# State-space input tables on GpSimd during the feed-forward stage, and the first state-space tile inside the u jobs

## What was changed

GpSimd makes the bp tables of all eight tiles at the start of the feed-forward stage and stores them to memory; ScalarE waits for the last of them before its ninth pair of up jobs, whose results overwrite their place. VectorE makes BB and the reversed powers in the output projection of block one (parts 6 and 7 of its parameter work). BB and the bp tables are loaded again during the u jobs, the bp tables into two buffers. `states_in` of tile 0 runs ahead of the last u job, VectorE's `states` of tile 0 during it. The second half of US is loaded after the kernel of tile 2, and each bp load stands ahead of the cp load of its round. Cut to its core:

```diff
+def t_u(m):
+    return T_U + m if m < DT - 1 else T_SSM + 1
+
+
 def t_zs(m):
-    return T_SSM + 2 + 3 * m if m else T_SSM
+    return T_SSM + 2 + 3 * m
 
 
 def t_turned(m):
 
-    return T_SSM + 3 * m if m else T_SSM + 1
+    return T_SSM + 3 * m if m else T_SSM - 1
...
+                if m == 0:
+                    sp.dma_start(BM[:], bmat).then_inc(mat_landed, 16)
...
             def load_bp(m):
-                sp.wait_ge(bq_stored[m % 2], 32 * ((m + 1) // 2))
-                sp.wait_ge(bt_turned, m)
-                for x, dst in enumerate((BPR, BPI)):
-                    sp.dma_start(dst[:].rearrange("p a j q -> p (a j q)"), bp_dram[m, x]).then_inc(bp_landed, 16)
+                for x, dst in enumerate((BPR[m % 2], BPI[m % 2])):
+                    sp.dma_start(dst[:].rearrange("p a j q -> p (a j q)"), bp_dram[m, x]).then_inc(bp_landed[m % 2], 16)
...
-            for x in range(2):
-                sp.wait_ge(cq_stored[x], 16 * DT)
-            for m in range(2):
-                load_cp(m)
+                if m == 4:
+                    sp.wait_ge(bb_stored, 32)
+                    for x, dst in enumerate((BBR, BBI)):
+                        sp.dma_start(dst[:].rearrange("p a q -> p (a q)"), bb_dram[x]).then_inc(bb_landed, 16)
+                if m in (5, 6):
+                    sp.wait_ge(bq_stored[0], 16 * DT)
+                    sp.wait_ge(bq_stored[1], 16 * DT)
+                    sp.wait_ge(cq_stored[0], 16 * DT)
+                    sp.wait_ge(cq_stored[1], 16 * DT)
+                    load_bp(m - 5)
+                    load_cp(m - 5)
...
             for k in range(4):
                 load_one(N_SSM + k)
-                store_u(4 + k)
                 if k == 0:
                     load_us(0)
-            load_us(1)
+                store_u(4 + k)
...
-            load_bp(1)
             load_kernel(0)
             for m in range(DT):
                 if N_SSM + 4 + m < N_ATT:
                     load_one(N_SSM + 4 + m)
+                if m + 2 < DT:
+                    sp.wait_ge(bt_turned, m + 1)
+                    load_bp(m + 2)
                 if m >= 1 and m + 1 < DT:
                     sp.wait_ge(y_done, m)
                     load_cp(m + 1)
-                if m + 2 < DT:
-                    load_bp(m + 2)
                 if m + 1 < DT:
                     load_kernel(m + 1)
+                if m == 1:
+                    load_us(1)
...
+            for m in range(DT - 1):
+                job2(N_U + m, t_u(m), X2H, X2L, xl_ready if m == 0 else None, 2 * DT)
...
+            states_in(0)
+            job2(N_U + DT - 1, t_u(DT - 1), X2H, X2L)
             for m in range(DT):
                 job2(N_SSM + m, t_zs(m), X2H, X2L)
-                if m == 0:
-                    states_in(0)
-                else:
+                if m:
                     turn_y(m - 1)
                 if m + 1 < DT:
                     states_in(m + 1)
...
-            repeat(act, FT, 2, up)
+            repeat(act, BQ_ALIVE, 2, up)
+            act.wait_ge(bq_ready, DT)
+            for k in range(2):
+                act.wait_ge(bq_stored[k], 16 * DT)
+            act.wait_ge(bb_stored, 32)
+            repeat(act, FT - BQ_ALIVE, 2, lambda i: up(i + BQ_ALIVE))
...
+            for m in range(DT):
+                if m == DT - 1:
+                    kernel_out(0)
+                split_hi(N_U + 3 + m)
...
+                if part == 6:
+                    dve.wait_ge(mat_landed, 16)
+                    wide = [P, PAIRS, GP]
+                    frb, fib = FR[:].unsqueeze(2).to_broadcast(wide), FI[:].unsqueeze(2).to_broadcast(wide)
+                    cmul(BQ[0][:], BQ[1][:], frb, fib, BM[:, 0], BM[:, 1], C1[:], C2[:])
+                    dve.nop().then_inc(bb_made, 1)
+                if part == 7:
+                    for j in range(SUB):
+                        dve.tensor_copy(RVR[:, :, j], PWR[:, :, SUB - 1 - j])
+                        ins = dve.tensor_copy(RVI[:, :, j], PWI[:, :, SUB - 1 - j])
+                    ins.then_inc(pow_ready, 1)
...
-            def inputs(m):
-
-                ps = slice(PT_ * m, PT_ * (m + 1))
-                w = [P, PT_, SUB, GP]
-                rr, ri = (x[:, ps].unsqueeze(3).to_broadcast(w) for x in (RVR, RVI))
-                bbr, bbi = (x[:, ps].unsqueeze(2).to_broadcast(w) for x in (BBR, BBI))
-                k1, k2 = (x[:].rearrange("p (a j) q -> p a j q", a=PT_) for x in (C1, C2))
-                o_r, o_i = (BQR[m % 2], BQI[m % 2]) if m else (BPR, BPI)
-                if m >= 3:
-                    dve.wait_ge(bq_stored[m % 2], 32 * ((m - 1) // 2))
-                mul(k1, bbr, rr)
-                mul(k2, bbi, ri)
-                add(o_r[:], k1, k2, ALU.subtract)
-                mul(k1, bbr, ri)
-                mul(k2, bbi, rr)
-                dve.tensor_tensor(o_i[:], k1, k2, ALU.add).then_inc(bq_ready, 1)
-                dve.wait_ge(bq_ready, m + 1)
...
+                if m == DT - 2:
+                    states(0)
+            for m in range(DT):
                 split_lo(N_SSM + m + 3)
-                if m == 0:
-                    states(0)
...
+            pool.wait_ge(bb_made, 1)
+            for x in range(2):
+                pool.dma_start(bb_dram[x], BQ[x][:].rearrange("p a q -> p (a q)")).then_inc(bb_stored, 16)
+
+            def inputs(m):
+
+                ps = slice(PT_ * m, PT_ * (m + 1))
+                w = [P, PT_, SUB, GP]
+                rr, ri = (x[:, ps].unsqueeze(3).to_broadcast(w) for x in (RVR, RVI))
+                bbr, bbi = (x[:, ps].unsqueeze(2).to_broadcast(w) for x in BQ)
+                k1, k2 = (x[:].rearrange("p (a j) q -> p a j q", a=PT_) for x in (C1, C2))
+                if m >= 2:
+                    pool.wait_ge(bq_stored[m % 2], 32 * (m // 2))
+                link(tt(k1, bbr, rr))
+                link(tt(k2, bbi, ri))
+                link(tt(BQR[m % 2][:], k1, k2, ALU.subtract))
+                pool.dma_start(bp_dram[m, 0], BQR[m % 2][:].rearrange("p a j q -> p (a j q)")).then_inc(bq_stored[m % 2], 16)
+                link(tt(k1, bbr, ri))
+                link(tt(k2, bbi, rr))
+                tt(BQI[m % 2][:], k1, k2, ALU.add).then_inc(bq_ready, 1)
+                pool.wait_ge(bq_ready, m + 1)
+                pool.dma_start(bp_dram[m, 1], BQI[m % 2][:].rearrange("p a j q -> p (a j q)")).then_inc(bq_stored[m % 2], 16)
+
+            for m in range(DT):
+                inputs(m)
...
+            pool.wait_ge(h_ready, 2 * DT)
+            pool.memset(TK[0][:], 0.0).then_inc(tk_zeroed, 1)
+            for k in range(2):
+                pool.wait_ge(u_stored[k], 16 * DT // 2)
+            pool.memset(TK[1][:], 0.0).then_inc(tk_zeroed, 1)
```

More of the change, by code:

```diff
@@ L350, in build @@
         TS = place("TS", [P, 2, 4 * PAIRS])
+        BM = place("BM", [P, 2, PAIRS, GP])
+        C1 = place("C1", [P, PAIRS, GP])
+        C2 = place("C2", [P, PAIRS, GP])
+        BQ = [place(f"BQ{x}", [P, PAIRS, GP]) for x in range(2)]
+        place, _ = places(U[5], U[3] + FT * SEQ * 4)
+        RVR = place("RVR", [P, PAIRS, SUB])
+        RVI = place("RVI", [P, PAIRS, SUB])
+        BQR = [place(f"BQR{k}", [P, PT_, SUB, GP]) for k in range(2)]
+        BQI = [place(f"BQI{k}", [P, PT_, SUB, GP]) for k in range(2)]
+        BQ_ALIVE = (U[4] - U[3]) // (SEQ * 4)
+        assert BQ_ALIVE == 8
         place, _ = places(M1 + 8480, M1 + 8480 + 4 * L1)
@@ L368, in build @@
         BBI = place("BBI", [P, PAIRS, GP])
[L369 to L373, removed]
         YT = place("YT", [P, SUB, PT_, GP])
@@ L378, in build @@
         GS = place("GS", [GP, GT * P])
-        BQR = [place(f"BQR{k}", [P, PT_, SUB, GP]) for k in range(2)]
-        BQI = [place(f"BQI{k}", [P, PT_, SUB, GP]) for k in range(2)]
+        BPR = [BPR, place("BPR1", [P, PT_, SUB, GP])]
+        BPI = [BPI, place("BPI1", [P, PT_, SUB, GP])]
         place, at7 = places(M1, M2)
@@ L423, in build @@
         cp_dram = nc.dram_tensor("cp_dram", (DT, 2, P, PT_ * (SUB + 1) * GP), F32).ap()
+        bb_dram = nc.dram_tensor("bb_dram", (2, P, PAIRS * GP), F32).ap()
         bp_dram = nc.dram_tensor("bp_dram", (DT, 2, P, PT_ * SUB * GP), F32).ap()
@@ L523, in build @@
         bq_ready = sem("bq_ready")
+        bb_made = sem("bb_made")
+        bb_stored = sem("bb_stored")
+        bb_landed = sem("bb_landed")
         bq_stored = [sem(f"bq_stored{k}") for k in range(2)]
-        bp_landed = sem("bp_landed")
+        bp_landed = [sem(f"bp_landed{k}") for k in range(2)]
         dd_ready = sem("dd_ready")
@@ L656, in _ @@
             sp.dma_start(res_dram, H[:].rearrange("p (m t) -> p m t", m=DT)[:, :, META:]).then_inc(res_saved, 16)
-            sp.dma_start(BM[:], bmat).then_inc(mat_landed, 16)
             def load_cp(m):
@@ L1041, in _ @@
                 sum_squares2(Q_PRE2 + m, m == 0, m == DT - 1)
-            for m in range(DT):
-                job2(N_U + m, T_U + m, X2H, X2L, xl_ready if m == 0 else None, 2 * DT)
```

(50 more changed lines are left out.)

## What the kernel has to compute

```python
h = h + rms_norm(conv_gated_mlp(rms_norm(h, ...), ...), ...)      # end of block one
u_s, z_s, q_lat, kv_lat, ... = split(norm(h) @ w_in_2)            # block two
abar = exp((a_re + i a_im) * dt);  bbar = (abar - 1) / a * b      # per group and state
s_t  = abar * s_(t-1) + bbar @ u_t                                # scan over positions
y    = Re(c @ s_t) + d * u_t
y_s  = glu(gelu(y)) * silu(z_s) ...
```

## The kernel as it stood

| what | value |
|---|---|
| median of 3 runs | 1920.56 us (1919.16 to 1924.77) |
| profiled execution, its own time | 1920.75 us |
| span of the profile | 1919.0 us |
| TensorE busy | 1790.4 us, 93% |
| VectorE busy | 1071.2 us, 56% |
| GpSimd busy | 204.4 us, 11% |
| feed-forward up stage, 770 to 1012 us | TensorE busy all 242 us, GpSimd 37.6 us |
| u jobs to end of the last tile, 1168 to 1349 us | the stretch of the change |

### One profiled run, no edit

How to read it: one execution, slowest core, us unless ns; L and a number is a source line. 1 busy time by engine, 2 the same in 40 slices (tenths; PEclk the granted TensorE clock), 3 DMA queues, 4 the chain that set the end, 5 groups by cost and what they waited for, 6 DMA issues and landing times.

```text
span 1919.0 us, 31049 instructions
## 1 busy us (share of the span) xinstructions
PE 1790.4 (93%) x11869; PEld 1579.1 (82%) x11869; DVE 1071.2 (56%) x1612; ACT 902.8 (47%) x1190; POOL 204.4 (11%) x362
## 2 busy tenths in 40 slices
PE   5899999999999996999999987799899999899996
PEld 4899999999999995999998855688677777788884
DVE  4455555556333358555544348886567677645443
ACT  4566766676533344333332232255455655633332
POOL 0011111011000010800005740100000000000001
PEclk8999999999999998999999999899999999999998
DMA  3222222222122252322224414944111211233322
GB/s 116 87 77 67 66 87 66 77 87 78 62 92 89 96 163 70 100 87 91 95 95 133 143 68 170 217 140 123 56 50 61 78 65 55 77 99 103 133 95 97
DMA packets 71441, 182.81 MB, mean 95 GB/s; under 512 B 22916, under 2 KB 23108, under 8 KB 71240
## 3 DMA queue, kind: packets, MB, share of 16 engines
q1 hardware_dynamic: 68824, 172.89, 28.8%
q0 software_dynamic: 2544, 8.91, 1.3%
HBM read 162.62 MB, written 16.80 MB: 93 GB/s over the span
## 4 chain that ended last, share of the span: by engine, by line
PE 63%; DVE 15%; ACT 8%; issue 7%; DMA 4%; SPq 2%; POOL 1%; ACTq 0%; DVEq 0%
PE J L796 24%; PE J L1035 14%; PE J L808 6%; PE J L1006 6%; DMA WR<-weights 3%; DVE WL L1742 2%; PE J L1205 2%; PE J L1156 1%; POOL E L2421 1%; ACT E L1355 1%; ACT E L1351 1%; PE J L1072 1%; PE Z L882 1%; SPq L709 1%; DVE MX L2296 1%
## 5 line engine op out<-in xcount | busy, mean ns | idle before, releaser
L1742 DVE TENSOR_TENSOR WL<-WR,WH 128x1024 fp32r<-128x1024 f32 x271 | 343.8, 1269 | 292.1 <-ACT WH L1284 282.4
L1284 ACT ACTIVATE WH<-WR 128x1024 fp32r<-128x1024 f32 x271 | 285.5, 1054 | 229.3 <-DMA WR<-weights 101.3
L796 PE MATMUL J<-XH,WH 128*128 128x264 f32 (+1 forms) x1376 | 286.1, 289 | 26.6 <-DVE XL L1746 18.8
L796 PE MATMUL J<-XH,WL 128*128 128x264 f32 (+1 forms) x1376 | 280.9, 286 | 0.0
L796 PE MATMUL J<-XL,WH 128*128 128x264 f32 (+1 forms) x1376 | 280.9, 286 | 0.0
L796 PEld LDWEIGHTS J<-XH,WH 128*128 128x128 f32 x1376 | 217.2, 191 | 33.0 <-issue 20.3
L796 PEld LDWEIGHTS J<-XL,WH 128*128 128x128 f32 x1376 | 215.9, 191 | 0.0
L796 PEld LDWEIGHTS J<-XH,WL 128*128 128x128 f32 x1376 | 215.2, 191 | 0.0
L2421 POOL TENSOR_SCALAR_AFFINE_SELECT E<-E 128x128 f32<-128x128 f32 (+1 forms) x160 | 52.5, 365 | 446.3 <-DVE E L1814 238.8
L1035 PE MATMUL J<-X2H,WH 128*128 128x512 f32 x168 | 71.2, 424 | 15.7 <-DVE X2L L2116 9.2
L2439 POOL TENSOR_TENSOR SA<-SQ 128x512 f32<-128x512 f32 (+1 forms) x3 | 3.9, 1298 | 703.8 <-ACT SQ L1528 513.5
(11 more groups left out here) (451 smaller groups left out, 4224.8 us busy)
## 6 DMA issues: line engine op xcount, KB each, us to landing
WR<-weights SPq DMA_DIRECT2D x271, 512.0 KB, 3.5
cp_dram<-CQR POOLq DMA_DIRECT2D x8, 288.0 KB, 2.5
cp_dram<-CQI POOLq DMA_DIRECT2D x8, 288.0 KB, 2.4
CPR<-cp_dram SPq DMA_DIRECT2D x8, 288.0 KB, 4.0
CPI<-cp_dram SPq DMA_DIRECT2D x8, 288.0 KB, 4.2
X<-tokens SPq DMA_DIRECT2D x4, 528.0 KB, 5.2
H<-tokens SPq DMA_DIRECT2D x8, 264.0 KB, 4.0
res_dram<-H SPq DMA_DIRECT2D x1, 2048.0 KB, 8.0
```

The costliest lines, as they stand in the source:

```text
L796: mm = pe.matmul(o[:, 512 * h:512 * h + half], ws[:, s, w], xs[:, a:a + half], start=(k == 0 and i == 0), stop=(k == 7 and i == 2))
L1284: act.activation(WH[:, n % SPLIT, :], WR[:, n % RAW, :], ACT.Copy).then_inc(w_hi, 1)
L1742: dve.tensor_tensor(WL[:, n % SPLIT, :], WR[:, n % RAW, :], WH[:, n % SPLIT, :].bitcast(F32), ALU.subtract).then_inc(w_lo, 1)
```

## Measured

The kernel needs nearly the same time, 0.4% more.

| what | before | after |
|---|---|---|
| median (range) | 1919.8 us (1918.87 to 1924.77, 6 runs) | 1930.25 us (1924.47 to 1933.53, 6 runs) |
| ratio, 95% interval | | 1.004 (1.0025 to 1.0055) |
| span of the profiled execution | 1919.0 us | 1931.8 us |
| TensorE busy | 1790.4 us | 1789.5 us |

The kernel became slower, by 0.25 to 0.55%; the two medians differ by 10.5 us, 0.54%, at the upper end of that. TensorE does the same work; what changed is where it waits and at which clock. The profiled execution of the changed kernel, 1933.53 us, is the longest of its six, so its gaps are somewhat larger than a typical run's.

A forecast was written before the change was run, and what follows sets the result against it. It took TensorE as the bound where the change acts, held up by three gaps; 16 us gained less 15.5 us lost (US half 10, bp loads 4, copies 1.5) is nearly nothing, so 1919 us, range 1908 to 1928.

The forecast's parts named there:

- 14 us for both orders: SyncE's queue in the tile loop: about 10 us for the second US half and 4 us for the bp loads.
- The gain: In and behind the u jobs: closing the gaps saves at most 18 us, less about 2 us, so 16 us.
- the three gaps: TensorE waits: 7.5 us for tile 1's bp table, 6.5 us in two u-result buffer waits; 3.9 us more lost to clock.
- a deduction: In the u jobs: about 2 us off for copying the last buffer and the turned u, awaited by tile 0's state inputs.
- The US half: Between tile 2's kernel and tile 3's cp tables: 5.78 us issue, 2 us transfers, 2 us clock, about 10 us.
- The bp loads: Ahead of cp in SyncE's queue: 0.32 us issue per transfer plus bytes, 1 us in each of four tiles, 4 us.
- The copies ahead of the norm: After the output projection: sixteen small copies ahead of the norm add some 1.5 us.
- The sum: Whole kernel: 16 us gained less 15.5 us lost, nearly nothing; within 0.3% given 0.45, faster 0.33.
- the strongest way to the other side: Tile loop: second US half and bp loads delay several tiles, each with a clock drop, 1929 us; slower had chance 0.22.

## Afterwards

### Why the prediction was wrong

The main cause of the slowdown is the new order of the loads in SyncE's queue. The second half of the turned u (US), eight loads, was put ahead of the cp table (the output products) of tile 3, and the bp loads (the input products) ahead of the cp load in every round; TensorE waits for those cp tables, 21.1 us in all where it waited 1.3 us before. With both orders put back and all the rest of the change kept, the kernel took 1914.82 us against 1922.61 us for the kernel before in the same comparison, a ratio of 0.9959 (0.9944 to 0.9974), where the change as made gave 1.004 (1.0025 to 1.0055). Each order put back alone brought about half of that: 0.9997 for the US half, 0.9999 for the bp loads.

The prediction saw this wait coming and sized it too small: 14 us for both orders, where seven tiles took 25.4 us longer. That sum is the step that failed. Two of its terms were mis-sized, the bytes of the US half and the bp loads.

- **The gain.** The prediction said that the three gaps in and behind the u jobs would close, worth 16 us after a deduction. This held: to the end of tile 0 the changed kernel's profiled execution, the slowest of its six, gained 12.8 us, and three kernels that differ from it only in later loads gained 17.7 to 18.6 us in the same stretch. What varies is the wait in the middle of the u jobs for the copy of a u result, for which the prediction had taken off 2 us: 4.5 us in the one and 1.3 to 2.3 us in the others. In the one the copy stands behind a weight that landed late, and around the wait the granted clock was 0.69.
- **The US half.** The prediction counted 5.78 us of issue time, 2 us for the transfers and 2 us for the clock. The transfers were mis-sized. The wait for the cp table of tile 3 was 13.23 us. With the half behind cp it was 2.96 us; with the half issued by GpSimd's queue, which took the issue off SyncE and left the bytes, it was 8.81 us. So the bytes cost 5.5 to 5.9 us and not 2. Eight short loads in its place, issue with 1/32 of the bytes, made the wait 7.78 us, so issue cost 4.4 to 4.8 us, a little under the term. These are one execution each. The remaining 2.96 us, with neither, had no term for this tile. The clock behind the 13.2 us gap was 0.73 over 10.03 busy us, 2.7 us, near the term. The tile took 30.0 us instead of 14.3: 15.8 us against the 10 us predicted. Put behind cp, the half made the tile loop 10.2 us shorter, all of it wait and none of it clock; that this is near the predicted 10 us is chance, since the prediction compared with the kernel before, where the half was loaded during the u jobs, and behind cp it still costs time (the last point of this list).
- **The bp loads.** The prediction gave them 1 us in each of four tiles, for their issue and their bytes. In the profiled execution the tiles other than that of the US half lost 9.7 us together. Putting the bp loads behind cp again, alone, brought those tiles down by 8.1 us, the whole tile loop by 10.6 us, and the time by 0.0041 of the kernel, about 8 us; the term should have been twice as large or more. As a wait it was near: the four waits fell by 4.9 us. What had no term here is the clock: behind two of those waits, of 2.02 and 2.74 us, the granted clock was 0.90 and 0.88, and TensorE was busy 15.8 us in each of these two tiles where the same work took 14.2 us with the bp loads behind cp and the clock at 1.00. The prediction had counted a clock drop only behind the long gap.
- **The copies ahead of the norm** were put at 1.5 us. The copies took that, but the norm began 2.4 us later; the making of BB, ahead of the last weight splits before them, is the likely rest.
- **The sum.** With 12.8 us of gain, 15.8 and 9.7 us in the tiles and 2.4 us ahead of the feed-forward stage, the last tile ends 15 us later than before; by the end of the span 12.8 us are left of it in the profiled execution. Where the later 2.2 us were won back was not sought. The prediction named the outcome, several tiles delayed with a clock drop and 1929 us, as the strongest way to the other side, but gave a slower kernel a chance of 0.22 only.
- **Still open.** With both orders put back the tiles still took 10.6 us longer than before: TensorE was idle 6.3 us more, and its 4.2 us more of busy time are lower clock. Most of it, 6.9 us, is in the tile behind the US half, which holds a wait of 4.3 us for the cp table of tile 4; so the half costs time at both places in the loop at which SyncE loaded it, and no better place was tried.

### What to carry to other kernels

Where several loads share a queue, put first the one for which an engine will wait soonest, and price what stands ahead of it three times: the time in which the queue issues it, the time in which its bytes hold the DMA engines, and the clock that TensorE loses behind the wait, which here fell behind waits of 2 us too. Moving the load to another engine's queue saved the first price only. Before filling a queue on whose loads an engine already waits (0.7 us at the longest here), find the stretch in which that queue itself waits.

### What the runs showed of the hardware

What loads cost the one behind them in a queue has two parts of similar size here. TensorE's wait for a 288 KB table was 2.96 us with nothing ahead of it but the other loads and the store of its round, 7.78 us with the issue of eight loads ahead of it and 1/32 of their bytes, 8.81 us with their 1 MB of bytes issued from another queue, and 13.23 us with both, one execution each.

TensorE's granted clock fell behind short waits, but not behind each: in the changed kernel it was 0.90 and 0.88 in the stretches behind waits of 2.02 and 2.74 us, and 1.00 behind another wait of 2.02 us and one of 1.12 us.

VectorE slows down while GpSimd makes the tables, in the feed-forward up stage, and it costs the kernel nothing here. VectorE's groups, 771 to 859 us, first of the kernel before, then of the changed one (busy us, mean ns of one):

```profile
L1742 DVE TENSOR_TENSOR WL<-WR,WH 128x1024 fp32r<-128x1024 f32 x16 | 19.7, 1231 | 2.1 <-ACT WH L1284 0.5
L1910 DVE TENSOR_SCALAR CV<-PP,PRM 128x512 f32<-128x512 f32 x7 | 3.4, 487 | 19.6 <-ACT PP L1499 19.6
L2071 DVE TENSOR_TENSOR CT<-J,VT 128x512 f32<-128x512 f32 x8 | 5.5, 692 | 10.9 <-PE J L808 10.9
```

```profile
L1767 DVE TENSOR_TENSOR WL<-WR,WH 128x1024 fp32r<-128x1024 f32 x16 | 30.9, 1930 | 2.0 <-ACT WH L1303 0.5
L1935 DVE TENSOR_SCALAR CV<-PP,PRM 128x512 f32<-128x512 f32 x8 | 9.9, 1241 | 0.6 <-ACT PP L1519 0.5
L2105 DVE TENSOR_TENSOR CT<-J,VT 128x512 f32<-128x512 f32 x8 | 5.4, 678 | 0.0
```

The split of a weight, with two operands in SBUF, went from 1231 to 1930 ns and the first tap of the convolution (`CV<-PP`) from 487 to 1241 ns, while the product that reads one operand from PSUM (`CT<-J`) stayed at 692 and 678 ns. The Trainium skill, "SBUF — State Buffer", section "SBUF: two separate sides", says that a GpSimd operation takes a port pair which it shares with VectorE as an exclusive lock for the whole instruction, and so does a VectorE operation that runs in a two-port mode or, against a GpSimd operation that reads SBUF, has two SBUF inputs. The rows of the split and of the product agree with it; which mode the tap ran in no row shows. Of the subtractions that split a result (`FL<-CT,FH`, two operands in SBUF), the one that started at 780.07 us, beside a GpSimd product, took 1.54 us, while those at 803.66 and 814.77 us, which fell into the 0.6 us in which GpSimd issued a store, took 0.69 us as before. VectorE still had idle time in this stage (77.0 of these 88 us busy, 44.9 before), and TensorE stayed busy throughout, 88 of 88 us in both kernels.
